# A mixture-of-experts layer on one core: expert loop of one expert per turn, token indices two experts ahead, weights in 2 MB transfers with 16 KB runs per partition

### What is the reference?

```python
def moe_ffn(h, w_router, b_router, w_gu, b_gu, w_dn, b_dn):
    ...
    logits = (tokens @ w_router + b_router).astype(jnp.float32)
    top_logits, top_idx = lax.top_k(logits, TOP_K)          # TOP_K = 4, N_EXPERTS = 32
    top_w = jax.nn.softmax(top_logits, axis=-1)
    ...
    def expert_block(args):
        tok_b, w_b, e = args
        xb = tokens[tok_b]
        gu = xb @ w_gu[e] + b_gu[e]                         # w_gu[e]: 1024 x 2048
        glu = jnp.minimum(gu[:, :D_FF], SWIGLU_LIMIT)
        lin = jnp.clip(gu[:, D_FF:], -SWIGLU_LIMIT, SWIGLU_LIMIT)
        act = glu * jax.nn.sigmoid(SWIGLU_ALPHA * glu) * (lin + 1)
        y = act @ w_dn[e] + b_dn[e]                         # w_dn[e]: 1024 x 1024
        return y * w_b[:, None].astype(y.dtype)
    ...
    out = jax.ops.segment_sum(y.reshape(n_rows, d), row_tok, num_segments=n_tok)
```

### What was edited?

One turn of the loop now handles one expert, and the ring holds exactly one expert's weights, 12 units, always at the same place. Gate-up weights come in four transfers of 2 MB (two rows, 16 KB, per partition), at most two in flight; down weights in four of 1 MB (two neighbouring rows, 8 KB, per partition, instead of two runs of 4 KB). The order of the contraction is changed to match: tokens and activations are transposed with a stride of two. TensorE frees units one by one as gate-up passes them, and down units as the last pass of down leaves them. The middle block joins the first and last block in one pass over gate-up. Down then runs for the first block alone, and after that for the last block, together with a middle one where there is one. The indices are computed two experts ahead, and the gather for the next expert's rows is issued just after the current rows were transposed. Columns of indices and weights are copied (`move_columns`) instead of alternating between two buffers. Loads of an expert also wait for the extra middle blocks of the one before (`extra_done`). Some semaphores are merged. The diff, cut to its core:

```diff
@@ -328,23 +324,31 @@
                 sp.dma_start(wout[:, k, :], w_out[0, k * P:(k + 1) * P, :]).then_inc(wout_in, 16)
             sp.wait_ge(biases_made, 2)
 
-            with sp.Fori(0, NE // WAYS) as it:
-                for u in range(WAYS):
-                    for i in range(PER_E):
-                        n, at, _ = weight_unit(u, i)
-
-                        back = (n - IN_FLIGHT) % UNITS
-                        sp.wait_ge(arrive[back], it * 48 + (before[back] + 16 * ((n - IN_FLIGHT) // UNITS + 1)))
-                        sp.nop().then_inc(settled, 1)
-                        sp.wait_ge(wfree, it * (WAYS * PER_E) + (n + 1))
-                        if i < GU_UNITS:
-                            src = w_gu[0, it * WAYS + u, i * P:(i + 1) * P, :]
-                            sp.dma_start(unit(at), src).then_inc(arrive[at], 16)
-                        else:
-                            d = i - GU_UNITS
-                            src = w_dn[0, it * WAYS + u, d * 2 * P:(d + 1) * 2 * P, :]
-                            sp.dma_start(unit(at).rearrange("p (h n) -> p h n", h=2),
-                                         src.rearrange("(h p) n -> p h n", p=P)).then_inc(arrive[at], 16)
+            pieces = [2 * g for g in range(KD // 2)] + [GU_UNITS + d for d in range(DN_UNITS)]
+
+            def load(e, n, landed_before, freed):
+                i = pieces[n]
+                if i < GU_UNITS:
+                    src = w_gu[0, e, i * P:(i + 2) * P, :].rearrange("(p h) n -> p (h n)", h=2)
+                    dst, last = ring[:, i * UNIT:(i + 2) * UNIT], i + 1
+                else:
+                    d = i - GU_UNITS
+                    src = w_dn[0, e, d * 2 * P:(d + 1) * 2 * P, :].rearrange("(p h) n -> p (h n)", h=2)
+                    dst, last = unit(i), i
+                back = pieces[n - (2 if i < GU_UNITS else 3)]
+                sp.wait_ge(arrive[back], landed_before + (before[back] + (16 if back < i else 0)))
+                sp.nop().then_inc(settled, 1)
+                sp.wait_ge(wfree, freed + last)
+                sp.dma_start(dst, src).then_inc(arrive[i], 16)
+
+            for n in range(len(pieces)):
+                load(0, n, 0, 1)
+            sp.wait_ge(tables_ready, 1)
+            with sp.Fori(1, NE) as e:
+                sp.wait_ge(extra_done, loads(sp, 2, e) + 1)
+                sp.nop().then_inc(settled, 1)
+                for n in range(len(pieces)):
+                    load(e, n, e * 16, e * PER_E + 2)
 
             sp.wait_ge(moe_done, 1)
             for i in range(NT):
...
@@ -436,9 +440,12 @@
                 then(ins)
             pool.nop().then_inc(gate2_ready, 1)
 
-            def gather(n):
+            def gather(n, turned_=None):
                 pool.wait_ge(gidx_ready, n)
                 pool.nop().then_inc(settled, 1)
+                if turned_ is not None:
+                    pool.wait_ge(xt2_done, turned_)
+                    pool.nop().then_inc(settled, 1)
                 pool.indirect_dma_start(xg, None, h2_dram, bass.IndirectOffsetOnAxis(ap=gidx[0:SLOTS, :], axis=0),
                                         bounds_check=T - 1, oob_is_err=False).then_inc(gathered, 16)
 
...
+            with pool.Fori(0, NE) as e:
+                mids = loads(pool, 1, e)
+                m0 = loads(pool, 0, e)
+                with pool.If(e > 0):
+                    settle(FIRST, e)
+                    settle(LAST, e)
...
+                    pool.nop()
+                gather(e + 3, e + 2)
+                pool.wait_ge(cols_moved, e + 1)
+                add_rows(FIRST, sidx[:, 0:1], e + 1)
+                add_rows(LAST, sidx[:, 1:2], e + 1)
+                with pool.If(mids > 0):
...
@@ -1016,11 +1016,23 @@
                 dve.scalar_tensor_tensor(ysb[r], ps[Y_BANK[r]][:, 0:256], w, gate2q, ALU.mult, ALU.mult
                                          ).then_inc(y_ready[r], 1)
 
-            def slot_columns(par, n):
+            def slot_columns(n):
                 dve.wait_ge(spread_done, n)
-                at = ps[6][:, 384:390].rearrange("p (r n) -> p r n", r=3)
-                dve.tensor_tensor(sidx[par], at[:, :, 0], jcol.broadcast_to([P, 3]), ALU.add)
-                dve.tensor_copy(wcol[par], at[:, :, 1]).then_inc(spread_read, 1)
+                at = ps[Y_BANK[LAST]][:, 256:262].rearrange("p (r n) -> p r n", r=3)
+                dve.tensor_tensor(sidx_next, at[:, :, 0], jcol.broadcast_to([P, 3]), ALU.add)
+                dve.tensor_copy(wcol_next, at[:, :, 1]).then_inc(spread_read, 1)
+
+            def move_columns(e):
+                dve.wait_ge(spread_read, e + 1)
+                dve.wait_ge(spent[FIRST], e + 1)
+                dve.wait_ge(spent[LAST], e + 1)
+                dve.tensor_copy(sidx, sidx_next)
+                dve.tensor_copy(wcol, wcol_next).then_inc(cols_moved, 1)
+
+            def gather_indices(n):
+                dve.wait_ge(idx_done, n + 1)
+                dve.wait_ge(gathered, n * 16)
+                indices(SLOTS, ps[7][0:SLOTS, 384:390], idxs, bw, itmp, gidx, n, idx_step, gidx_ready)
 
...
+            gather_indices(1)
+            with dve.Fori(0, NE) as e:
+                mids = loads(dve, 1, e)
+                m0 = loads(dve, 0, e)
+                make_onehot(e + 2, e + 2)
+                gather_indices(e + 2)
+                for r in (FIRST, LAST):
+                    act_a(r, e + 1)
+                    act_b(r, e + 1)
+                move_columns(e)
+                dve.wait_ge(cols_moved, e + 1)
+                slot_columns(e + 2)
+                with dve.If(mids > 0):
+                    dve.wait_ge(spent[MID], m0 + 1)
+                    dve.tensor_copy(sidx_m, sidx[:, 2:3])
+                    dve.tensor_copy(wcol_m, wcol[:, 2:3])
...
+                xt_copy(e + 2)
+                scale_y(FIRST, wcol[:, 0:1], e, e + 1)
+                dve.wait_ge(bias_used, e + 1)
+                make_pick(e + 1)
+                scale_y(LAST, wcol[:, 1:2], e, e + 1)
...
             def index_sums(e, n):
                 pe.wait_ge(onehot_ready, n)
                 for i in range(NT):
-                    ins = mm(ps[6][0:SLOTS, 384:390], onehot[:, i, :],
+                    ins = mm(ps[7][0:SLOTS, 384:390], onehot[:, i, :],
                              rows[:, bass.ds(e, 1), i, :].rearrange("p o n -> p (o n)"), i == 0, i == NT - 1)
                 ins.then_inc(idx_done, 1)
 
             def spread_slots(n):
                 pe.wait_ge(gidx_ready, n)
                 for r in range(3):
-                    ins = mm(ps[6][:, 384 + 2 * r:386 + 2 * r], spread[:, r, :], bw[0:SLOTS, :], True, True)
+                    ins = mm(ps[Y_BANK[LAST]][:, 256 + 2 * r:258 + 2 * r], spread[:, r, :], bw[0:SLOTS, :], True, True)
                 ins.then_inc(spread_done, 1)
 
-            def turn_rows(n, freed=0):
-                pe.wait_ge(spread_read, n)
+            def pairs(v):
+                return v.rearrange("s (g p h) -> s g h p", g=KD // 2, h=2)
+
+            def turn_rows(n):
                 pe.wait_ge(gathered, n * 16)
                 for k in range(KD):
                     ins = pe.transpose(ps[6 + k // 4][:, SLOTS * (k % 4):SLOTS * (k % 4) + SLOTS],
-                                       xg[:, P * k:P * k + P], ident[0:SLOTS, 0:SLOTS])
-                    if k == 0 and freed:
-                        ins.then_inc(wfree, freed)
+                                       pairs(xg)[:, k // 2, k % 2, :], ident[0:SLOTS, 0:SLOTS])
                 ins.then_inc(xt2_done, 1)
 
             pe.nop().then_inc(idx_x_done, 1)
+            pe.nop().then_inc(extra_done, 1)
             index_sums(0, 1)
             pe.wait_ge(lists_ready, 1)
             spread_slots(1)
             turn_rows(1)
+            pe.wait_ge(xT_hi, 1)
+            index_sums(1, 2)
             pe.wait_ge(tables_ready, 1)
-            with pe.Fori(0, NE // WAYS) as it:
-                for u in range(WAYS):
-                    e = it * WAYS + u
...
-                    def arrived(i):
-                        n, at, use = weight_unit(u, i)
-                        pe.wait_ge(arrive[at], it * 48 + (before[at] + 16 * (use + 1)))
-
-                    def gate_up(blocks, first=False, between={}):
-
-                        for r, _ in blocks:
-                            for j in range(4):
-                                ins = mm(ps[r][32 * j:32 * j + 32, :], pick, bgu_j[:, :, j, :], True, False)
-                                if first and r == FIRST and j == 0:
-                                    ins.then_inc(wfree, DN_UNITS)
-                        for k in range(KD):
-                            if first:
-                                arrived(k)
-                            if k in between:
-                                between[k]()
-                            w = unit(weight_unit(u, k)[1]).rearrange("p (h j n) -> p h j n", h=2, j=4)
-                            for r, x_of in blocks:
```

(202 more changed lines are left out.)

259 lines of the change are left out of this document (88 added, 171 removed).

### Where does the old version spend its time?

How to read it: one execution, slowest core, us unless ns; L and a number is a source line. 1 busy time by engine, 2 the same in 40 slices (tenths; PEclk the granted TensorE clock), 3 DMA queues, 4 the chain that set the end, 5 groups by cost and what they waited for, 6 DMA issues and landing times.

```text
span 1538.7 us, 33324 instructions
## 1 busy us (share of the span) xinstructions
PE 1292.7 (84%) x12680; PEld 591.0 (38%) x12681; DVE 445.4 (29%) x1426; ACT 178.7 (12%) x465; POOL 211.1 (14%) x179
## 2 busy tenths in 40 slices
PE   5999988949987997697879987888799889869984
PEld 2356454423433443333333333343344334323432
DVE  3279865451221222022112221211122212211222
ACT  3033233110000000000000000000000000000002
POOL 0000712021111111111111111111011111101111
PEclk9999999969999999799889999999899989979997
DMA  9845127248999799979998999999999999998984
GB/s 329 325 148 181 42 77 313 82 167 311 393 375 363 256 359 383 372 282 389 368 340 322 384 368 348 346 383 395 338 366 374 353 341 392 346 386 334 373 327 134
DMA packets 106844, 479.56 MB, mean 312 GB/s; under 512 B 12768, under 2 KB 25456, under 8 KB 71696
## 3 DMA queue, kind: packets, MB, share of 16 engines
q1 hardware_dynamic: 87104, 449.35, 75.7%
q0 software_dynamic: 15072, 18.75, 6.2%
q10 hardware_dynamic: 4432, 8.09, 1.5%
HBM read 463.70 MB, written 17.04 MB: 312 GB/s over the span
## 4 chain that ended last, share of the span: by engine, by line
PE 77%; issue 12%; DVE 7%; DMA 3%; ACT 1%; SPq 1%; POOL 0%; DVEq 0%; POOLq 0%; ACTq 0%
PE ps L1127 73%; PE ps L1408 2%; DMA reg_h<-h_rows,small 2%; DVE reg_x L850 1%; PE ps L1452 1%; DMA ring<-in_w_ada 1%; PE ps L1249 1%; DVE small L816 1%; DVE ring L818 0%; SPq L300 0%; DVE ring L795 0%; DMA ring<-moe_rows 0%; DVE ring L1120 0%; DVE reg_x L1004 0%; DVE reg_x L1006 0%
## 5 line engine op out<-in xcount | busy, mean ns | idle before, releaser
L1127 PE MATMUL ps<-ring,reg_h 128*32 128x512 f32 (+2 forms) x5312 | 676.5, 603 | 0.0
L1127 PEld LDWEIGHTS ps<-ring,reg_h 128*32 128x32 f32 (+1 forms) x5312 | 208.1, 116 | 377.4 <-issue 369.7
L1127 PE MATMUL ps<-ring,reg_x 128*32 128x256 f32 x5056 | 309.4, 405 | 0.0
L448 POOL DMA_INDIRECT moe_rows<-reg_h,small x79 | 122.5, 1550 | 842.0 <-DVE reg_h L1016 823.6
L1127 PEld LDWEIGHTS ps<-ring,reg_x 128*32 128x32 f32 x5056 | 180.3, 118 | 115.7 <-issue 26.7
L646 ACT ACTIVATE reg_x<-reg_x 128x256 f32<-128x256 f32 x79 | 32.9, 416 | 1000.0 <-DVE reg_x L1003 1000.0
L1127 PE MATMUL ps<-reg_s,reg_q 128*32 128x256 bf16 (+1 forms) x632 | 52.4, 381 | 96.4 <-issue 83.2
L1016 DVE SCALAR_TENSOR_TENSOR reg_h<-ps,small,mod 128x256 f32<-128x256 f32 x79 | 36.7, 484 | 313.1 <-PE ps L1127 313.1
L1127 PE MATMUL ps<-reg_h,ring 128*128 128x512 f32 (+1 forms) x272 | 98.1, 612 | 3.9 <-DVE mod L869 2.8
L1408 PE MATMUL ps<-ident,reg_h 96*128 96x96 f32 x264 | 36.3, 294 | 69.1 <-issue 65.4
L1003 DVE TENSOR_SCALAR reg_x<-ps 128x256 f32<-128x256 f32 x79 | 33.3, 422 | 201.6 <-PE ps L1127 201.6
(11 more groups left out here) (223 smaller groups left out, 780.5 us busy)
## 6 DMA issues: line engine op xcount, KB each, us to landing
ring<-in_w_gu SPq DMA_DIRECT2D x256, 1024.0 KB, 7.8
ring<-in_w_dn SPq DMA_DIRECT2D x128, 1024.0 KB, 9.3
ring<-in_w_ada SPq DMA_DIRECT2D x16, 1024.0 KB, 4.9
ring<-in_w_ada SPq DMA_DIRECT2D x14, 512.0 KB, 12.4
ring<-in_w_in SPq DMA_DIRECT2D x16, 448.0 KB, 10.0
ring<-in_w_out SPq DMA_DIRECT2D x8, 512.0 KB, 7.2
reg_x<-in_x SPq DMA_DIRECT2D x4, 512.0 KB, 8.1
reg_q<-in_x ACTq DMA_DIRECT2D x1, 2048.0 KB, 16.4
```

Source lines behind the costliest of these rows:

```text
L448: pool.indirect_dma_start(acc_dram, bass.IndirectOffsetOnAxis(ap=ids, axis=0), ysb[r], None, bounds_check=(T + NPAD) * 4 - 1, compute_op=A ...
L1127: return pe.matmul(o, l, r, start=start, stop=stop, **kw)
```

### What were the times without the change?

| | |
|---|---|
| time, median of 3 runs | 1542.97 us (1536.28 to 1547.73) |
| profiled execution, its own time | 1540.41 us |
| its span | 1538.7 us |
| TensorE (PE) busy | 1292.7 us, 84% |
| VectorE (DVE) busy | 445.4 us, 29% |
| GpSimd (POOL) busy | 211.1 us, 14% |
| mean granted TensorE clock | 0.924 of full speed |
| DMA | 479.56 MB, mean 312 GB/s over the span |
| q1 (transfers issued by SyncE) | 449.35 MB, 75.7% of the 16 DMA engines' span |
| q0 (gathers and row additions of GpSimd) | 18.75 MB, 6.2% |

### Did it help?

Change in run time: -6.1%.

The kernel after takes 1444.66 us (median of 4, 1443.91 to 1450.33), the kernel before took 1539.62 us in the same session: a ratio of 0.939, with a 95% interval of 0.933 to 0.945. That is 95 us less, where 60 less were forecast; the time lies inside the range, near its lower end.

What follows compares the result with a forecast made beforehand. The prediction took DMA continuity to bound the expert loop: 70 us less at 381 GB/s, 10 us given back by the smaller ring, so 60 us less than 1,543: 1,483 us, range 1,435 to 1,535.

Steps and rivals of the forecast that it cites:

- Transfers set the end of the expert loop: Expert loop: time set by how continuously DMA runs; 400.17 MB at 381 GB/s take 1,050 us instead of 1,120, 70 less.
- The 64.4 us ahead of the transposes are the gather's, and the earlier gather removes them: Transposes of gathered rows: TensorE idles 64.4 us, about 2 us per expert, for the late gather; indices two experts ahead remove it.
- More loop turns as a cost: Expert loop: more loop turns listed among what the change adds, with no size of their own.
- The smaller ring and larger transfers give back 10 us: Experts with a middle block, where TensorE is slower: the ring of 12 units instead of 16 gives back 10 us.
- Weights start earlier during gate-up: Gate-up: units freed one by one let the next expert's weights start during gate-up instead of after it; no separate size.
- Part of the wait for the activations hides behind down: Down of the first block: part of the wait for the activations hides behind it; no separate size.
- The way to the other side: Middle-block experts: 12 units stop transfers, TensorE waits for weights, 3 us more per expert; about 1,575 us; slower by over 1%: 0.09.

### Why was the prediction right on the time and wrong on the cause?

**The main cause.** The kernel before was too long for TensorE to keep its loop body. At the seven jumps back of its four-expert loop TensorE stood idle 59.2 us, and ahead of the transposes of gathered rows, after a jump over code that wasn't run, 64.4 us. All its waits marked "issue" in the loop come to 147.1 us, in the kernel after to 37.6 us. Two runs show that the length of the program alone does this. With code removed from the kernel before that never runs with these inputs, the same work took 1460.4 us instead of 1538.7, and the idle time ahead of the transposes fell from 64.4 to 0.6 us. With the kernel after written out for four experts per turn, the same work took 1842.5 us instead of 1444.7, with 330.8 us of such waits. In 19 of the 22 waits ahead of the transposes, and in all seven at the jumps back, a packet of the instruction queue was under way. The packets don't name the engine that they are for; that these are TensorE's is taken from their timing. The kernel after had no such packet from 385 us on, in 31 turns. The Trainium skill, in "Runtime: NRT & Kernel Launch", section "Instruction fetch mechanics", states that a taken branch whose target lies outside the current window of two pages forces a fetch by DMA before execution goes on. This case agrees: in a stall of 3.9 us the instruction queue moved one packet, and its packets fell from 175 to 16 in the whole kernel.

The stalls cost more than their own length. With the never-run code removed, and counted from the first expert to the last, TensorE was idle 49.7 us less and busy 36.8 us less for the same products, at a granted clock of 0.97 instead of 0.92.

**Transfers set the end of the expert loop: right for the kernel after, wrong for the kernel before.** The prediction held that TensorE waited for late weights already in the kernel before. Its list of waits there has none for weights, only the 147.1 us marked "issue" and 15.8 us for ScalarE and VectorE, and the chain that ended last was 3% DMA and 77% TensorE. What transfers could have moved was held up by TensorE, and TensorE by its instructions. For the rate the prediction took the best stretch of the kernel before, 381 GB/s, for the whole loop. The kernel after held 385 GB/s over its loop, and the chain became 44% DMA. 400.17 MB take 1,039 us at 385 GB/s and 1,121 us at 357: that is 82 us. Counted from the first expert to the last, the loop is 104.7 us shorter (1034.2 instead of 1138.9); it starts 6.3 us later, at 348 instead of 342 us and not at the 375 us of the description, and the part behind the start of the last expert is 1.7 us longer.

**The 64.4 us ahead of the transposes are the gather's, and the earlier gather removes them: wrong.** This is the step that failed. The profile marks this wait "issue", which names no releaser; the prediction supplied one from the order of the code. In the idle time looked at, 729.9 to 733.7 us, no packet of the gather's queue moved, in 20 of the 22 waits none was under way, and over the whole kernel TensorE waited 8.2 us for gathered rows. With the late gather put back into the kernel after, the time was 1457.1 us, 12 us more and not 64.

**More loop turns as a cost: wrong.** The prediction named them among what is added. The turns are 32 instead of 8, and a jump back costs about 1 us instead of 7 to 10, as the short body is kept. The waits ahead of gate-up at every fourth expert, 59.2 us, were not in the sum at all, though they were in the trace as "issue".

**The smaller ring and larger transfers give back 10 us: not seen.** The 10 us rested on no row, and no run changed the ring alone. In windows of 100 us no share of DMA below 0.97 is seen from 380 to 1380 us. SyncE waited 81.0 us for TensorE from 350 to 1410 us, against 102.1 us for the transposes alone in the kernel before from 450 to 1500.

**Weights start earlier during gate-up: right, and small.** With the gate-up units freed together again the kernel took 1466.2 us, 22 us more. Some 14 us of that go with 5.3 MB less that were moved from 340 to 440 us, the rest with a rate of 386 instead of 391 GB/s behind it.

**Part of the wait for the activations hides behind down: right, and small.** TensorE waited 10.9 us for ScalarE's copies in the kernel before; in the kernel after its list of waits has no such line.

**Longer runs.** The prediction claimed nothing for them, and with the short runs back the kernel took 1451.3 us at 383 GB/s: no difference outside the intervals.

**The way to the other side.** TensorE was to wait for weights, 3 us more per expert. It did wait for weights, 44.0 us in the loop (24.0, 18.3 and 1.7), about 1.4 us per expert, but these replaced 109.5 us of waits for instructions. The 1,575 us named for it don't come out of its terms: 96 us for 32 experts on top of the forecast give 1,579, and with the gather's wait turned into waits for weights 1,639.

**Why the number came out all the same.** The sum rested on what the transfers can move once TensorE no longer holds them up, and that holds whatever the hold-up is. That it did go away was luck as far as the prediction goes: the earlier gather, which it named first, had next to no part in the long waits, and what removed them, the short loop body with its many turns, it counted as a cost. The time came out 38 us below the forecast, as the 10 us weren't given back and the loop became 104.7 us shorter instead of 70.

### What carries over to other kernels?

Idle time of an engine that is marked "issue", comes behind a jump and repeats with the loop's period is to be checked against the instruction queue before a data dependence is blamed: look into the idle window, and see which queue moved packets in it. Code that never runs isn't free in a loop with jumps: taking it out of the kernel before gave 78 us, where the whole change gave 95. Here a loop body that is kept from turn to turn was worth far more than one written out for four experts (1444.7 against 1842.5 us), and going from four experts to two, with a body that is still loaded in every turn, doubled the jumps (1552.7 us, with a ring of 12 units instead of 16).

### What did the runs show of the hardware?

- How long a body may be is bracketed, for the code of all engines together. The kernel after, written out for four experts, loads 3.75 MB in 8 turns, which is an estimate of 117 KB per expert for its code; with one expert per turn only 0.26 MB are loaded in the whole kernel, and nothing behind 385 us, so it isn't loaded again. A body that loads at most 156 KB per turn (2.49 MB in 16 turns) is loaded every turn. The Trainium skill, in "Advanced Engine Details and Errata", section "ISA Cache", gives TensorE 128 KB. No run contradicts that, but TensorE's own part of either body wasn't measured, so it isn't tested either. The page "Runtime: NRT & Kernel Launch" of the Trainium skill, section "Instruction fetch mechanics", says of the instruction memory that it is only two cache lines, of 16 KB each. If TensorE's part of the kept body is longer than these 32 KB, 31 turns without a packet of instructions don't fit that, and the measurement decides.
- The price of a jump goes with the packet. In the kernel after a jump back without one costs 0.6 to 1.2 us. In the kernel before, jumps back with one or two packets cost 7.1 to 10.5 us, and jumps over code inside the body with one packet 1.7 to 4.1 us.
- The clock falls with a stall. TensorE did nothing from 628.4 to 638.8 us of the kernel before. These are three windows of 2 us, in the stall and behind it (length; PE, PEld, DVE, ACT and POOL busy; granted clock, DMA share, GB/s):

```profile
631.00:633.00 2.00, 0.00 (x0) 0.00 (x0) 0.00 (x0) 0.00 (x0) 1.55 (x1) 1.00 1.33 422
635.00:637.00 2.00, 0.00 (x0) 0.00 (x0) 0.56 (x1) 0.00 (x0) 0.00 (x0) 0.50 1.04 323
641.00:643.00 2.00, 2.00 (x13) 0.44 (x9) 0.00 (x0) 0.00 (x0) 0.00 (x0) 0.50 0.98 393
```

The granted clock went from 1.00 (2.4 GHz) to 0.50, its lower level of 1.2 GHz, and was still there when the products began again: the first 32 gate-up products took 5.67 us, against 3.62 us where no stall came before them. The mean granted clock was 0.924 before, 0.967 after and 0.872 with four experts per turn in the kernel after.
